# Expert stage of an encoder block: gate and up products with the expert weights stationary, the down product first in a turn, and other places for loads and clears

**Profiler page.** The page is one execution under the profiler, slowest core; times in us unless marked ns, Lnnn a source line. Parts: engine busy times, 40 slices in busy tenths (PEclk is TensorE's granted clock), DMA queues, the critical chain, the costliest instruction groups (busy, mean ns, idle before and its releaser), DMA issues.

```text
span 1694.1 us, 30990 instructions; the slowest of 8 cores (1611.6 to 1694.1 us)
## 1 busy us (share of the span) xinstructions
PE 1224.6 (72%) x9858; PEld 842.7 (50%) x9858; DVE 839.5 (50%) x1913; ACT 675.1 (40%) x1294; POOL 771.8 (46%) x1133
## 2 busy tenths in 40 slices
PE   1669988988988978979999984188897886830000
PEld 1457766767666756757776852044443443410000
DVE  2236555655545645646655656046443432433354
ACT  1336445535534634535644541044454543520000
POOL 4334544644454554555555425345454533443341
PEclk8789999989998998999999987589999988975555
DMA  9999998999999999899999528899999889769998
GB/s 195 176 151 127 154 121 70 159 126 97 121 130 107 112 139 85 113 143 106 111 163 105 75 64 173 229 322 312 329 301 327 268 268 299 234 222 320 313 320 283
DMA packets 111147, 316.50 MB, mean 187 GB/s; under 512 B 23533, under 2 KB 26990, under 8 KB 106496
## 3 DMA queue, kind: packets, MB, share of 16 engines
q0 software_dynamic: 67904, 169.04, 64.0%
q1 hardware_dynamic: 38480, 128.70, 26.2%
q10 hardware_dynamic: 4608, 16.78, 2.4%
HBM read 389.99 MB, written 143.16 MB: 315 GB/s over the span
## 4 chain that ended last, share of the span: by engine, by line
PE 47%; DMA 34%; issue 6%; DVE 5%; POOL 4%; another core or an unknown queue 2%; ACT 2%; SPq 0%; DVEq 0%; POOLq 0%; ACTq 0%
DMA arena<-web_scr,arena 11%; PE ps L423 9%; DMA arena<-x 9%; DMA arena<-y_scr,arena 9%; PE ps L592 7%; PE ps L331 6%; PE ps L412 3%; PE ps L450 3%; PE ps L611 3%; PE ps L342 3%; DMA arena<-w_in 2%; DMA out<-arena 2%; PE ps L435 2%; PE ps L439 2%
## 5 line engine op out<-in xcount | busy, mean ns | idle before, releaser
L423 PE MATMUL ps<-arena 128*128 128x256 bf16 x2048 | 263.1, 283 | 23.7 <-issue 23.6
L592 PE MATMUL ps<-arena 128*128 128x512 bf16 x768 | 214.0, 410 | 68.4 <-DMA arena<-web_scr,arena 66.9
L423 PEld LDWEIGHTS ps<-arena 128*128 128x128 bf16 x2048 | 205.4, 101 | 56.6 <-issue 22.6
L1446 POOL DMA_INDIRECT arena<-web_scr,arena x96 | 94.9, 988 | 193.4 <-PE ps L611 180.8
L743 ACT ACTIVATE arena<-ps 128x512 bf16<-128x512 f32 x128 | 76.3, 599 | 243.9 <-PE ps L423 211.6
L972 DVE SCALAR_TENSOR_TENSOR arena<-arena,ps 128x512 f32<-128x512 bf16 x128 | 86.6, 686 | 152.8 <-PE ps L439 132.2
L1327 POOL TENSOR_TENSOR arena<-arena 128x256 bf16<-128x256 f32 x128 | 105.3, 831 | 117.6 <-DVE arena L972 114.7
L592 PEld LDWEIGHTS ps<-arena 128*128 128x128 bf16 x768 | 73.4, 103 | 152.0 <-issue 96.7
L331 PE MATMUL ps<-arena 128*128 128x256 bf16 x1024 | 133.1, 285 | 14.6 <-DMA arena<-w_in 14.6
L1233 DVE SCALAR_TENSOR_TENSOR arena<-arena,ps 128x256 f32<-128x256 bf16 x96 | 40.6, 423 | 200.5 <-ACT arena L848 200.1
L709 ACT ACTIVATE arena<-ps,arena 128x512 bf16<-128x512 f32 x188 | 125.1, 682 | 27.7 <-PE ps L371 23.7
(11 more groups left out here) (205 smaller groups left out, 2506.3 us busy)
## 6 DMA issues: line engine op xcount, KB each, us to landing
web_scr<-we_l POOLq DMA_DIRECT2D x128, 384.0 KB
y_scr<-arena SPq DMA_DIRECT2D x96, 512.0 KB, 8.5
arena<-x SPq DMA_DIRECT2D x64, 512.0 KB, 10.9
out<-arena SPq DMA_DIRECT2D x32, 512.0 KB
arena<-out SPq DMA_DIRECT2D x32, 512.0 KB, 11.8
out<-arena ACTq DMA_DIRECT2D x32, 512.0 KB, 10.3
h_scr<-arena SPq DMA_DIRECT2D x32, 256.0 KB
arena<-w_in POOLq DMA_DIRECT2D x3, 2048.0 KB, 65.2
```

The source lines that it names most:

```text
L423: ins = e.matmul(pg[:, half * 256:(half + 1) * 256], lhsT=Win[:, k, base + m * 128:base + (m + 1) * 128], rhs=hT[s % 2][:, k, :], start=(k ...
L592: ins = e.matmul(psb[1 + t % 2][:, :], lhsT=XT[t % 3][:, k, :], rhs=Wge[w][:, k, :], start=(k == 0), stop=(k == 7))
L1446: e.indirect_dma_start(out=Wall[w], out_offset=None, in_=web_d[:, :], in_offset=bass.IndirectOffsetOnAxis(ap=widx[:, b:b + 1], axis=0), bo ...
```

**Timings so far.**

- median of 3 runs: 1695.66 us
- the profiled execution: 1695.66 us, span 1694.1 us (core 5; the cores span 1611.6 to 1694.1)
- busy share of the span: PE 72%, PEld 50%, DVE 50%, ACT 40%, POOL 46%
- chain that ended last: PE 47%, DMA 34%, issue 6%, DVE 5%, POOL 4%
- costliest lines in it that the change touches: weight loads 11%, gathers of results 9%, L592 7%, L611 3%
- gate and up product, L592: 214.0 us busy, idle before it 68.4, of which the weight loads end 66.9
- start of the first gate and up product, end of the last block's chain, end: about 1095, 1498, 1694 us

**Task.**

```python
def hierarchical_moe(h, ...):                 # after attention, conv and w_out: x = x + merged @ w_out
    ...                                       # top-1 of 4 groups, then top-2 of 8 experts: 2 experts of 32 per token
    order = jnp.argsort(expert)
    dest = pad_starts[e_sorted] + ...         # rows sorted by expert, each expert padded to blocks of 128 rows
    x_pad = jnp.zeros((n_rows, d), h.dtype).at[dest].set(hf[tok])
    def expert_block(args):
        xb, e = args                          # (128, 1024) rows, one expert
        hid = jax.nn.silu(xb @ w_gate[e]) * (xb @ w_up[e])      # 1024 -> 256
        return hid @ w_down[e]                                  # 256 -> 1024
    y_pad = lax.map(expert_block, (...))
    y = y_pad[dest] * gates[order][:, None]
    out = jnp.zeros((t, d), h.dtype).at[tok].add(y)
x = x + hierarchical_moe(rmsnorm(x), ...)     # 4096 tokens of 1024 per core
```

**Patch.**

- The gate and up products take 128x128 pieces of the expert weights as the stationary side and the turned tokens as the moving side: 16 matmuls of 128 columns for gate, 16 for up. The hidden values come out turned; the two transposes of them and ScalarE's copy (`hidT_copy`) are gone. Gate and up lie in separate PSUM banks, and the tanh waits for gate alone (`pe_gt`).
- In each turn the down product of the block before comes first, then gate and up of the block, then the token transposes of block t + 2.
- The first 17 residual tiles are loaded from ScalarE's queue in one go, before step 16's work; before, SyncE loaded 8 there and 9 after its last stores.
- The last 15 residual tiles are loaded as the last blocks of the six chains end, three per block; before, during the last stage.
- GpSimd clears the token buffers inside step 16; VectorE passes the barrier before it makes the token list; the first loads alternate weights and tokens.

```diff
-        hid = [M.alloc(256) for _ in range(2)]
         hidT = [M.alloc(256).rearrange("p (f n) -> p f n", f=2) for _ in range(2)]
         bar = M.alloc(16, F32)
         print("phase2 arena bytes", M.off * 2)
+
+        PS_G = [psb[1][:, 0:256], psb[2][:, 0:256]]
+        PS_U = [psb[3][:, 0:256], psb[7][:, 0:256]]
...
@@ -586,23 +588,18 @@
                 e.wait_ge(sem["dve_xT"], t + 1)
                 if t >= 2:
                     e.wait_ge(sem["dve_hid"], t - 1)
-                for k in range(8):
-                    if k == 4 and t >= 1:
-                        hid_transposes(t - 1)
-                    ins = e.matmul(psb[1 + t % 2][:, :], lhsT=XT[t % 3][:, k, :], rhs=Wge[w][:, k, :], start=(k == 0), stop=(k == 7))
+                for f in range(2):
+                    for k in range(8):
+                        ins = e.matmul(PS_G[t % 2][:, f * 128:(f + 1) * 128], lhsT=Wge[w][:, k, f * 128:(f + 1) * 128], rhs=XT[t % 3][:, k, :], start=(k == 0), stop=(k == 7))
+                ins.then_inc(sem["pe_gt"], 1)
+                for f in range(2):
+                    for k in range(8):
+                        ins = e.matmul(PS_U[t % 2][:, f * 128:(f + 1) * 128], lhsT=Wge[w][:, k, 256 + f * 128:256 + (f + 1) * 128], rhs=XT[t % 3][:, k, :], start=(k == 0), stop=(k == 7))
                 ins.then_inc(sem["pe_gu"], 1)
-
-            def hid_transposes(t):
-                e.wait_ge(sem["dve_hid"], t + 1)
-                if t >= 1:
-                    e.wait_ge(sem["act_hidT"], t)
-                for f in range(2):
-                    ins = e.transpose(out=psb[3][:, :].bitcast(BF16)[:, f * 128:(f + 1) * 128], in_=hid[t % 2][:, f * 128:(f + 1) * 128], identity=identb)
-                ins.then_inc(sem["pe_hidT"], 1)
 
             def down(t):
                 w, b = step_block(t)
-                e.wait_ge(sem["act_hidT"], t + 1)
+                e.wait_ge(sem["dve_hid"], t + 1)
                 if t >= 1:
                     e.wait_ge(sem["act_y"], t)
                     e.wait_ge(sem["dve_y"], t)
@@ -614,11 +611,10 @@
             token_transposes(0)
             token_transposes(1)
             for t in range(NB):
+                if t >= 1:
+                    down(t - 1)
                 gate_up(t)
                 token_transposes(t + 2)
-                if t >= 1:
-                    down(t - 1)
-            hid_transposes(NB - 1)
             down(NB - 1)
...
+            def x2_loads():
+                e.wait_ge(sem["pe_g"], 8 * NS)
+                e.wait_ge(sem["dst0"], 16 * ((X2N + 1) // 2))
+                e.wait_ge(sem["dst1"], 16 * (X2N // 2))
+                for i in range(X2N):
+                    e.dma_start(out=x2p[i], in_=out[i * 128:(i + 1) * 128, :]).then_inc(sem["dx2p"], 16)
...
+                if it == NS:
+                    x2_loads()
...
-            def hidT_copy(t):
-                if t >= 2:
-                    e.wait_ge(sem["pe_y"], t - 1)
-                e.activation(out=hidT[t % 2], in_=psb[3][:, 0:128].bitcast(BF16).rearrange("p (f n) -> p f n", f=2), func=AF.Copy)._wait_ge(sem["pe_hidT"], t + 1).then_inc(sem["act_hidT"], 1)
-
             xT_copy(0)
             xT_copy(1)
             for t in range(NB):
                 if t >= 1:
-                    hidT_copy(t - 1)
+                    y_copy(t - 1)
                 if t >= 2:
                     e.wait_ge(sem["dve_hid"], t - 1)
-                e.activation(out=tg[t % 2], in_=psb[1 + t % 2][:, 0:256], func=AF.Tanh, scale=0.5)._wait_ge(sem["pe_gu"], t + 1).then_inc(sem["act_tg"], 1)
+                e.activation(out=tg[t % 2], in_=PS_G[t % 2], func=AF.Tanh, scale=0.5)._wait_ge(sem["pe_gt"], t + 1).then_inc(sem["act_tg"], 1)
                 xT_copy(t + 2)
-                if t >= 1:
-                    y_copy(t - 1)
-            hidT_copy(NB - 1)
             y_copy(NB - 1)
...
-            e.scalar_tensor_tensor(out=hi2, in0=gtok[:, :, 0], scalar=-128.0, in1=mval, op0=ALU.add, op1=ALU.mult)._wait_ge(sem["dtokg"], 16)
-            e.tensor_copy(out=lo2, in_=gtok[:, :, 1]).then_inc(sem["dve_hi"], 1)
-            pid = psb[3][:, 0:NB]
-            step(e.tensor_scalar(out=cB, in0=pid, scalar1=4096.0 - 16384.0, scalar2=-4096.0, op0=ALU.is_ge, op1=ALU.mult)._wait_ge(sem["pe_idx"], 2))
-            e.scalar_tensor_tensor(out=tokidx, in0=pid, scalar=16384.0, in1=cB, op0=ALU.add, op1=ALU.add)._wait_ge(sem["dve_step"], steps[0]).then_inc(sem["dve_idx"], 1)
             e.wait_ge(sem["dve_gates"], NS)
...
             e.wait_ge(sem["ph2"], 1)
 
+            e.scalar_tensor_tensor(out=hi2, in0=gtok[:, :, 0], scalar=-128.0, in1=mval, op0=ALU.add, op1=ALU.mult)._wait_ge(sem["dtokg"], 16)
+            e.tensor_copy(out=lo2, in_=gtok[:, :, 1]).then_inc(sem["dve_hi"], 1)
+            pid = psb[3][:, 0:NB]
+            step(e.tensor_scalar(out=cB, in0=pid, scalar1=4096.0 - 16384.0, scalar2=-4096.0, op0=ALU.is_ge, op1=ALU.mult)._wait_ge(sem["pe_idx"], 2))
+            e.scalar_tensor_tensor(out=tokidx, in0=pid, scalar=16384.0, in1=cB, op0=ALU.add, op1=ALU.add)._wait_ge(sem["dve_step"], steps[0]).then_inc(sem["dve_idx"], 1)
...
@@ -1229,15 +1227,14 @@
             xT_copy(1)
             for t in range(NB):
                 if t >= 1:
+                    y_copy(t - 1)
                     e.wait_ge(sem["dve_hid"], t)
-                step(e.scalar_tensor_tensor(out=sg, in0=tg[t % 2], scalar=1.0, in1=psb[1 + t % 2][:, 0:256], op0=ALU.add, op1=ALU.mult)._wait_ge(sem["act_tg"], t + 1))
+                step(e.scalar_tensor_tensor(out=sg, in0=tg[t % 2], scalar=1.0, in1=PS_G[t % 2], op0=ALU.add, op1=ALU.mult)._wait_ge(sem["act_tg"], t + 1))
                 e.wait_ge(sem["dve_step"], steps[0])
                 if t >= 2:
-                    e.wait_ge(sem["pe_hidT"], t - 1)
-                e.tensor_tensor(out=hid[t % 2], in0=psb[1 + t % 2][:, 256:512], in1=sg, op=ALU.mult).then_inc(sem["dve_hid"], 1)
+                    e.wait_ge(sem["pe_y"], t - 1)
+                e.tensor_tensor(out=hidT[t % 2].rearrange("p f n -> p (f n)"), in0=PS_U[t % 2], in1=sg, op=ALU.mult)._wait_ge(sem["pe_gu"], t + 1).then_inc(sem["dve_hid"], 1)
                 xT_copy(t + 2)
-                if t >= 1:
-                    y_copy(t - 1)
...
+            def clear_tokens(r0, r1):
+                if r0 == 0:
+                    e.wait_ge(sem["pe_g"], 8 * NS)
+                for r in range(r0, r1):
+                    ins = e.memset(xb[r], 0.0)
+                if r1 == XR:
+                    ins.then_inc(sem["const_pool"], 1)
...
+                if it == NS:
+                    clear_tokens(0, 4)
                 x2_rstd(p, 0)
                 expert_cast(it, 2)
+                if it == NS:
+                    clear_tokens(4, 6)
                 x2_rstd(p, 1)
+                if it == NS:
+                    clear_tokens(6, XR)
                 scatter(it - 2)
...
-            e.wait_ge(sem["pe_g"], 8 * NS)
-            for r in range(XR):
-                ins = e.memset(xb[r], 0.0)
-            ins.then_inc(sem["const_pool"], 1)
-            e.wait_ge(sem["const_pool"], 2)
...
@@ -1456,15 +1461,14 @@
                                      in_offset=bass.IndirectOffsetOnAxis(ap=tokidx[:, b:b + 1], axis=0), bounds_check=last_t, oob_is_err=False).then_inc(sem["dxb%d" % (t % XR)], 16)
 
             weights(0)
+            e.wait_ge(sem["const_pool"], 2)
             e.wait_ge(sem["dve_idx"], 1)
-            for t in range(3):
-                tokens(t)
-            weights(1)
-            weights(2)
-            for t in range(3, XR):
-                tokens(t)
-            for t in range(3, NCH):
+            tokens(0)
+            tokens(1)
+            for t in range(1, NCH):
                 weights(t)
+                tokens(t + 1)
+            tokens(NCH + 1)
             for t in range(NB):
                 tokens(t + XR)
                 weights(t + NCH)
...
-            def x2_load(i):
-                e.dma_start(out=x2p[i], in_=out[i * 128:(i + 1) * 128, :]).then_inc(sem["dx2p"], 16)
...
-                if it == NS:
-                    e.wait_ge(sem["pe_g"], 8 * NS)
-                    e.wait_ge(sem["dst0"], 16 * 9)
-                    e.wait_ge(sem["dst1"], 16 * 8)
-                    for i in range(8):
-                        x2_load(i)
...
-            for i in range(8, X2N):
-                x2_load(i)
             e.wait_ge(sem["ph2"], 1)
...
+            def x2_late(w):
+                e.wait_ge(sem["pe_y"], NB - NCH + w + 1)
+                if w == 0:
+                    for c in range(NCH):
+                        e.wait_ge(sem["dw%d" % c], 16 * CL)
+                for n in range(X2N + 3 * w, min(X2N + 3 * w + 3, NT)):
+                    e.dma_start(out=x2p[n], in_=out[n * 128:(n + 1) * 128, :]).then_inc(sem["dx2w"], 16)
+
             for t in range(NB):
                 results(t)
-            for n in range(X2N, NT):
-                e.wait_ge(sem["dve_o"], 2 * (n - X2N) + 1)
```

(5 more changed lines are left out.)

**Outcome.** Slower: a run takes 2.0% more time than it did.

The changed kernel is slower. The ratio of its time to that of before is 1.0196 (95% interval 1.0134 to 1.0258). The medians of all 12 runs each are 1773.38 us (1719.01 to 1884.73) and 1700.96 us (1692.35 to 1736.68). The ratio is of the undisturbed runs alone (changed kernel: 1719 to 1739 us), without those in which one half of the chip ran behind the other at a lower clock or which took over 1.5% more than the fastest. What is said of cores 0 to 3 against 4 to 7 holds in every one of the 12 runs: the mean of cores 0 to 3 lies 11 to 190 us above that of cores 4 to 7, in the fastest run too (by 43 us).

A forecast was written before the change was run, and what follows sets the result against it. The prediction took the expert stage to be bound by DMA, not TensorE, except in the last blocks. It summed 1695.7 + 3 - 12 - 9 - 7 = 1671 us and predicted 1670 us, range 1644 to 1696.

The forecast's parts named there:

- 32 matmuls of 128 columns take 1.80 us: Gate and up on TensorE: 56 ns per matmul with its weight load, 1.80 us per block against 2 x 0.87 us before.
- A stall of about 0.3 us: Before down in each block: 1.63 us to the written hidden tile, covered by up (0.90) and transposes (0.45); block about 3.4 us.
- Under DMA cover that costs nothing: Expert stage: the longer block is free while DMA bounds it; only the last ten blocks pay, some 3 us.
- Down first frees the weight buffers a block earlier, 7 us: Expert stage: weight loads start a block earlier and fill part of DMA's 16 us idle per 100 us, gaining about 7 us.
- The turnover gains 9 us: Turnover: nine residual loads leave the token scatter's stretch and first weights start before the token list is ready, about 9 us.
- The late residual tiles give 12 us: 15 residual tiles (7.9 MB) move from the DMA-bound last stage into the expert stage's half-idle end, filling about 12 us.
- The named way to slower: Stall of 0.3 us in every block, 17 loads holding up ScalarE and last stores: 29 us against about 20 gained, 1705 us.

**Why the prediction missed.**

The forecast was 1670 us, a gain of 1.5%; measured was a loss of 2.0% (1719 to 1739 us).

**Main cause.** With the down product first in a turn, TensorE reaches it 0.3 us after up ends, when it has only the token transposes behind it, and in nearly every one of 96 blocks it waits for the hidden tile (ahead of 90 of them on core 5, of all 96 on core 3). On cores 4 to 7 a block went from 3.16 to 3.79 us. On cores 0 to 3 the signals of up and of the token transposes come 1.0 to 1.5 us late besides, and a block took 4.7 to 4.9 us where it waited for nothing else; the expert stage there grew from 397 to 463 us on core 2 and from 401 to 472 on core 3, and by more on cores 0 and 1, which had a lower granted clock in part of it. With the down product alone put back behind the transposes, the ratio to the time before was 0.9994 (0.9936 to 1.0052; median of all runs 1671.7 us), though the transposes' signals were still 1.2 to 1.4 us late. So the order made the loss, and the stationary weights cost nothing that shows.

**"32 matmuls of 128 columns take 1.80 us": nearly.** 16 of them take 0.93 us from start to start, with the weight loads hidden, 58 ns each, so 32 take 1.87 us. The Trainium skill (TensorE: Matmul & The Clock Gate, "Back-to-back issue gap") gives about 81 ns for a matmul of 128 columns in a stream of loads and matmuls; the trace shows 58 ns here, and the measurement decides.

**"A stall of about 0.3 us": the step that failed.** For each block the forecast set 1.63 us from the end of one product's slot to the written hidden tile against 1.35 us of up and transposes. On cores 4 to 7 both came out: on core 5 gate's slot ends at 1242.57 us, the hidden tile is written at 1244.20, 1.63 us later, and the transposes' slots end at 1243.95, which leaves 0.25 us. What the sum left out, and so put at nothing, is the way from the written tile to the first down matmul: 0.36 us (1244.20 to 1244.56). The stall is 0.61 us. On cores 0 to 3 a second term that it put at nothing adds 0.96 us, the late signal: on core 3 the stall is 1.57 us (1244.88 to 1246.45).

It was also wrong in kind to count up as cover, since VectorE's multiply, which writes the hidden tile, needs up itself. Here that changed little, because the step ahead of the multiply ends at 1243.60 and up at 1243.66. It shows when up is longer: with each gate and up matmul streaming 256 columns, up took 1.80 us instead of 0.93 and the stall was still 0.56 us. What counts is from up's end on: 0.12 us to the multiply, 0.42 in it, 0.36 to the first down matmul, 0.90 in all, with only 0.29 us of transposes beside it.

**"Under DMA cover that costs nothing": true for half of the chip.** On core 5 the wait for weights at the gate product fell from 66.9 to 19.7 us and took up most of the stall:

```profile
PE ps L608 <- DVE arena L1236: 42.5, 90, 0.9
...
PE ps L593 <- DMA arena<-web_scr,arena: 19.7, 7, 5.3
```

(L608 is the down product, L1236 the multiply, L593 gate; the numbers are us in total, times, longest.) The expert stage of cores 4 to 7 took 405.3 us for 400.6. But a wait absorbs only its own length. On core 3 the stage before was 96 x 3.16 = 303 us of full pace and 98 us of waits and other delays (42.4 of them for weights at the gate product); after, it was 96 x 4.74 = 455 us and 17 us. The blocks grew by 152 us, 81 of which went into those delays, and 71 were left as loss. The signs were there before: on cores 0 to 3 of the old kernel a tenth of the readers in this stage started 0.5 to 2 us after TensorE's modelled end, on cores 4 to 7 none; the order of the turn hid it. I had looked at core 5 only.

**"Down first frees the weight buffers a block earlier, 7 us": not seen.** With the old loop and only the loads, clears and barrier moved, the stage took 398.4 us; with down first 405.3 on the cores without the lag. Whatever earlier loads gave is covered by the stall and can't be told from it.

**"The turnover gains 9 us": held in these single executions.** 40.7 to 31.4 us in the mean over the cores; 35.0 with the old loop, 29.6 with the down product back.

**"The late residual tiles give 12 us": 7 here.** The last stage fell from 187.7 to 180.7 us, to 183.7 with the down product back and to 186.3 with the old loop; with the doubled columns, where DMA had less to do at the end of the longer expert stage, it took 168.8. The loads did fill DMA at the end of the expert stage, but the last result stores stand behind them, and no gather starts before these land. The chain of waits of core 5, its longest pieces before and after (start us, us, what; L1481 and L1485 are the gathers):

```profile
1498.95 3.04 DMA y_scr<-arena
1502.74 0.99 POOL arena L1481
```

```profile
1458.96 15.60 DMA y_scr<-arena
1476.57 0.99 POOL arena L1485
```

The store takes 15.6 us to land instead of 3.0. The first gather starts at 1475.31 us, 18.2 us after the last block's down product starts, in place of 5.6, and DMA is then idle in part (the last two columns are DMA's busy share and GB/s):

```profile
1450.00:1460.00 10.00, 6.35 (x75) 4.61 (x73) 3.77 (x7) 2.56 (x5) 0.00 (x0) 1.00 1.03 409
1460.00:1470.00 10.00, 0.00 (x0) 0.00 (x0) 0.00 (x0) 0.00 (x0) 0.00 (x0) 0.50 1.02 383
1470.00:1480.00 10.00, 0.00 (x0) 0.00 (x0) 0.00 (x0) 0.00 (x0) 3.88 (x4) 0.50 0.45 134
```

**The named way to slower** was a stall in every block, priced at 96 x 0.3 us and 1705 us. The stall in every block came; its price was half of what cores 4 to 7 showed (0.61 us) and a fifth of what core 3 showed (1.57 us). It was named together with a hold-up of ScalarE by the 17 loads, of which nothing shows: with the loads moved and the old loop the ratio was 0.9937.

**What to carry to other kernels.**

Before a consumer is moved right behind its producer's last step, count from the end of that step alone, up to the start of the consumer and not only to the written tile: here 0.9 us of hand-over against 0.3 us of transposes. Keep one block of slack between a product and the matmul that consumes it; here it cost nothing that shows (ratio 0.9994) and hid signals that were over 1 us late. And read the timeline of a core of each die before changing an order: the slowest core before (core 5) was not of the die that became slowest.

**What the hardware showed beyond that.**

- TensorE's signals came late on cores 0 to 3 in the expert stage, in every kernel here but the one with doubled columns (with the old loop only now and then), and never on cores 4 to 7. In the changed kernel a block is 4 wide matmuls (down), then 40 pairs of weight load and 128-column matmul, 57 ns apart; the signal after the first 16 pairs was on time (0.01 us), that after 32 was 1.0 to 1.5 us late, that after 40 was 1.3 to 1.6 late. With down between gate and up, so that up and transposes follow the wide matmuls, these two were mostly on time (0.01 to 0.10 us in the median) and gate's, 40 pairs on, was 0.9 to 1.3 late. With down behind the transposes and no stall, the lag was 1.2 to 1.4 us behind the 40 pairs and 0.5 to 0.65 behind the four wide matmuls. At 112 ns a pair the lag was gone. By these figures the lag builds up with the number of close pairs in a row and drains over the wide matmuls and over a stall.
- The lag is not a slow array: with the down product in its old place core 3 kept 3.17 us a block with signals 1.4 us late. What holds the signals back stays open, and why only on cores 0 to 3; it wasn't tried. The granted clock is not it (1.00 on core 3 between 1200 and 1300 us, and the lag there was 1.1 us).
- On the same four cores the traces lack part of the semaphores' records. Before the change there are 70 to 78 records of the gate and up product's semaphore on cores 0 to 3, for 96 blocks, and 97 on each of cores 4 to 7; of all semaphores, 13,700 to 15,300 records on cores 0 to 3 and 16,200 to 17,100 on cores 4 to 7, in all six traces. So the recording itself is a suspect for the lag. Every time and span here comes from an execution with such records, and no run shows the kernels without them.
- The Trainium skill (NOTIFIC — the notification-queue block, "Interfaces") says that the block which writes out an engine's records can hold the engine back when an internal buffer fills; no run here shows whether that is what happened.
